# Norm ends with the sums of squares in token rows, a 128x2 root and reciprocal, and a spread by TensorE

## The chip, the cores and the metric

The kernel runs on one core of a Trainium2 chip. Its time is the device time of one launch in microseconds (us). Five engines work side by side: TensorE (PE for its matmuls, PEld for its weight loads), VectorE (DVE), ScalarE (ACT), GpSimd (POOL) and SyncE (SP), which here issues the weight transfers.

## What is computed

Two stacks of two layers each work on 256 tokens of width 1024. The first is a macaron block: a feed-forward part, a token mixer of three branches, a second feed-forward part, each closed by a layer norm; the second is a hybrid attention layer with an RMS norm ahead of the mixer and one ahead of the feed-forward part.

```python
def layer_norm(x, g, b):
    mu = jnp.mean(x32, -1, keepdims=True)
    var = jnp.mean(jnp.square(x32 - mu), -1, keepdims=True)
    return (x32 - mu) * lax.rsqrt(var + LN_EPS) * g + b

# first block, per layer l
y = swiglu_ffn(modulate(h, ...), ...)
h = layer_norm(DN_ALPHA * h + MACARON_WEIGHT * mod[:, 0, 2] * y, ln_g[l, 0], ln_b[l, 0])
y = hybrid_token_mixer(modulate(h, ...), ...)
h = layer_norm(DN_ALPHA * h + mod[:, 1, 2] * y, ln_g[l, 1], ln_b[l, 1])
y = swiglu_ffn(modulate(h, ...), ...)
h = layer_norm(DN_ALPHA * h + MACARON_WEIGHT * mod[:, 2, 2] * y, ln_g[l, 2], ln_b[l, 2])

# second block, per layer
inv = lax.rsqrt(jnp.mean(x32 * x32, axis=-1, keepdims=True) + EPS)   # rmsnorm, twice a layer
```

## The kernel before

All activations lie transposed: the 1024 channels in 8 tiles of 128 rows, the 256 tokens in columns, so `m.h`, `m.u` and `m.ac` are 128 x 8 x 256. Weights stream from memory through a ring of nine 128x1024 chunks. Each chunk is split into a high part (ScalarE, L1030 and L2279) and a low part (VectorE L1394 or POOL L1879 and their like), the activations too, and TensorE makes each product from three passes (`product3`, L444 to L446). Every engine has its own written-out program; semaphores order them.

A norm has to sum over channels, which lie in rows. Before the change `accumulate_ones` (L529) multiplies a 128x128 matrix filled with 1/1024 by each of the 8 tiles of 128x256, so that the mean of every token appears in all 128 rows of a 128x256 PSUM tile. For a layer norm this is done twice: for the mean of `m.h`, and, after VectorE has subtracted it (`centre`, L1434) and ScalarE has squared the result (L1093), for the mean square. Then ScalarE takes the root of the 128x256 tile (L1097), VectorE its reciprocal (`inverse_root`, L1438, into `m.rs_h`) and goes on to `enter` (L1407), which multiplies each tile by gain and `m.rs_h` into `m.u`; ScalarE makes the high part of it (L1041), VectorE the low part (L1416), and TensorE begins the products of the next stage with the tiles in that order (`up_first`, or the same loop in the mixer). Later in the stage `whole_h` (L1421) uses `m.rs_h` again.

There are three such layer norms per layer of the first block, numbered in the code by k: norm 0 after the first feed-forward part (it leads into the mixer), norm 3 after the mixer, norm 4 after the second feed-forward part. The layer norm inside the mixer (k = 1) and its RMS norm (k = 2) aren't touched. After norm 0 TensorE has 32 matmuls of its own to do at once, `modulation_rows` (L488); ahead of a feed-forward part it puts zeros into four PSUM banks (L544, L2228). In the second block `rms` does the same without a mean: squares (L2291, L2295), TensorE (L1989), root (L2297), reciprocal (L2505), products of u (L2508). It runs twice per layer (k = 0 ahead of the mixer, k = 1 ahead of the feed-forward part). So ten norm ends are touched in all: six layer norms and four RMS norms. The last layer norm of the first block and the first RMS norm of the second follow on one another without matrix work between; VectorE there finishes `m.h` (L1849, L1852) for both.

Of the kernel before, what the change touches and what calls it, by code (L numbers as in the profile page):

```python
# [38 lines left out]
NF2 = FF2 // P  # L39
# [82 lines left out]
MIX2 = E_BR  # L122
# [104 lines left out]
class Stream:  # L227
# [25 lines left out]
    sq=40, var=5, sd=5, sg=8, glu=8, copied=23, aconv=8, xconv=16, xsilu=16, kpe=2, rotp=12, rope=12,  # L253
    gelu=1, kc1=1, kcr=1, kc2=1, kcmp=1, vb=1, vbc=1, anrs=8, anorm=8, pv=8, outsg=3, gcopy=24, outm=24, dtexp=1, dtv=1,
    dtt=1, dttc=1, acs=1, acsc=1, xt=4, xdt=4, cb=4, cbm=4, bc=16, ee=16, arg=16, mm=16, yh=16, ysil=8, bnorm=8,
    cs=2, csr=2, cmx=2, cex=2, cp=2, ct=2, ptc=2, sc=16, nmx=16, ex=16, pr=16, tr=16, ptt=16, oc=4, vtt=2)
SIGNALS2 = dict(
    usq=16, uvar=2, usd=2, copied=11, hsq=4, hvar=9, hsd=9, qn=5, rotp=5, rope=5, dup=1,
    dupc=1, fexp=1, mt=1, rt=1, mtc=1, qk=4, qkm=4, bc=4, me=4, arg=4, ee=4, mm=4, num=4, absd=4, hh=4, hm=4,
    sc=4, nmx=4, ex=4, pr=4, tr=4, ptt=4, pv=4, oc=2, gcopy=8, outsg=1, outm=8, relu=NF2, hid=NF2, hidhi=NF2, hidlo=NF2, xres=8,  # L260
    umod=16, uhi=16, ulo=16, hi=2 * NF2 + MIX2, lo=NF2, lo_g=NF2 + MIX2, vtt=1, vtc=1)

SHARED = ("umod", "uhi", "ulo", "copied", "arg", "ee", "mm", "sc", "ex", "pr", "vtt")

# [10 lines left out]
def memory(nc, ctx):  # L275
# [221 lines left out]


def tensor1(nc, t, m, sem, stream, ada):
    ps, con = m.ps, m.con_of  # L500
# [3 lines left out]
    def layer(l):  # L504
# [26 lines left out]

        def layer_norm(at, src, sq, mu_bank, var_bank, resid_k):
            accumulate_ones(mu_bank, src, resid_k[0], resid_k[1], con("mean")).then_inc(sem["mu"], 1)
            rms(at[0], sq, var_bank)

        def rms(k, sq, bank):
            accumulate_ones(bank, sq, "sq", 8 * k, con("mean")).then_inc(sem["var"], 1)
# [49 lines left out]

        ffn(0, C_FFN0)
        layer_norm((0,), m.h, m.u, 4, 5, ("resid", 0))
        modulation_rows(t, mm, m, ada, ada.group(l, 1))  # L590

# [387 lines left out]
        for n in range(8):  # L979
# [6 lines left out]
            j += 1  # L986
        layer_norm((3,), m.h, m.u, 0, 1, ("resid", 8))


        ffn(1, C_FFN1)  # L990
        layer_norm((4,), m.h, m.u, 4, 5, ("resid", 16))

# [21 lines left out]
def scalar1(nc, a, m, sem, stream, ada, par_source, aside, con_source, con_b, next_hi):  # L1014
# [4 lines left out]
    def layer(l):  # L1019
# [68 lines left out]

        def squares(k, src, dst, signal, k0, var_bank, park=False):

            for n in range(ND):
                a.wait_ge(sem[signal], at(signal, k0 + n + 1))
                act(dst[:, n], src[:, n], ACT.Square).then_inc(sem["sq"], 1)  # L1093
            if park:
                a.dma_start(aside, src).then_inc(sem["aside"], 16)
            a.wait_ge(sem["var"], at("var", k + 1))
            act(m.sd, ps[:, var_bank, 0:S], ACT.Sqrt, bias=con("eps", 1)).then_inc(sem["sd"], 1)  # L1097

        if l == 0:
            first_highs(C_FFN0)  # L1100
        ffn(0, C_FFN0)
        squares(0, m.ac, m.u, "cent", 0, 5, park=True)
        high_u(1, m.uhi)
# [272 lines left out]
def vector1(nc, v, m, sem, stream, ada, squared):  # L1376
# [4 lines left out]
    def layer(l):  # L1381
# [22 lines left out]
        def enter(i, src):  # L1404

            for n in range(ND):
                stt(m.u[:, n], src[:, n], m.entry[:, 32 * i + n:32 * i + n + 1], m.rs_h[:], ALU.mult, ALU.mult)\  # L1407
                    .then_inc(sem["umod"], 1)
                if n >= 1:
                    low_of_u(i, n - 1)  # L1410
            low_of_u(i, ND - 1)

        def low_of_u(i, n):
            v.wait_ge(sem["uhi"], at("uhi", 8 * i + n + 1))
            hi = (m.uhi if i == 1 else m.uhi_ffn)[:, n]
            stt(m.ulo[:, n], m.u[:, n], m.entry[:, 32 * i + 8 + n:32 * i + 9 + n], hi, ALU.add, ALU.subtract)\  # L1416
                .then_inc(sem["ulo"], 1)
# [13 lines left out]
        def centre(k, src, bank_, k0, dst=None):  # L1431
            v.wait_ge(sem["mu"], at("mu", k + 1))
            for n in range(ND):
                tt((src if dst is None else dst)[:, n], src[:, n], ps[:, bank_, 0:S], ALU.subtract).then_inc(sem["cent"], 1)  # L1434

        def inverse_root(k, rs=m.rs):
            v.wait_ge(sem["sd"], at("sd", k + 1))
            nc.vector.reciprocal(rs, m.sd)  # L1438
            v.drain()

        def norm(at, bank_, dst=None):

            centre(at[0], m.h, bank_, 0, dst)
            inverse_root(at[1], m.rs_h[:])

# [102 lines left out]

        norm((0, 0), 4, m.ac)
        enter(1, m.ac)  # L1550
# [282 lines left out]
        residual(8, 1, lambda n: ps[:, bank(8 + n), 0:S], lambda n: v.wait_ge(done, done_at(C_WO + n)), lows)  # L1833
        norm((2, 3), 0)
        ffn(1, C_FFN1, keep_last, (lambda c: first_low(2, c)) if l + 1 < DEPTH else (lambda c: None))
        norm((3, 4), 4)

# [10 lines left out]
    for n in range(ND):  # L1848
        stt(m.h[:, n], m.h[:, n], m.ln_last[:, n:n + 1], m.rs_h[:], ALU.mult, ALU.mult).then_inc(sem["whole"], 1)  # L1849
    for n in range(ND):  # L1850
# [116 lines left out]
def tensor2(nc, t, m, sem, stream, pairs, con_b):  # L1967
# [4 lines left out]
    def layer(l):  # L1972
# [13 lines left out]
        def rms(k):  # L1986
            for n in range(ND):
                t.wait_ge(sem["usq"], at("usq", 8 * k + n + 1))
                last = mm(ps[:, 0, 0:S], con("mean"), m.sq[:, n], start=n == 0, stop=n == ND - 1)  # L1989
            last.then_inc(sem["uvar"], 1)  # L1990

# [274 lines left out]
def scalar2(nc, a, m, sem, stream, whole):  # L2266
# [4 lines left out]
    def layer(l):  # L2271
# [14 lines left out]
        def rms(k):  # L2286
            for n in range(ND):
                if k == 0 and l == 0:

                    a.wait_ge(whole, DEPTH * SIGNALS1["whole"] + n + 1)  # L2290
                    act(m.sq[:, n], m.h[:, n], ACT.Square, bias=m.ln_last[:, 8 + n:9 + n]).then_inc(sem["usq"], 1)  # L2291
                    continue
                if n % 2 == 0:
                    a.wait_ge(sem["xres"], at("xres", n // 2 + 1 if k == 1 else n // 2 - 3))
                act(m.sq[:, n], m.h[:, n], ACT.Square).then_inc(sem["usq"], 1)  # L2295
            a.wait_ge(sem["uvar"], at("uvar", k + 1))
            act(m.sd, ps[:, 0, 0:S], ACT.Sqrt, bias=con("eps2", 1)).then_inc(sem["usd"], 1)  # L2297

# [190 lines left out]
def vector2(nc, v, m, sem, stream, pairs, con_b):  # L2489
# [4 lines left out]
    def layer(l):  # L2494
# [442 lines left out]
```

## Time and profile before

| | us |
|---|---|
| median of 3 runs | 2737.66 (2734.34 to 2740.24) |
| the profiled execution | 2727.87 |
| its span on the core | 2726.2 |
| TensorE matmuls busy in the span | 2572.6 (94%) |
| VectorE, ScalarE, POOL busy | 1800.0, 1183.8, 997.0 |
| mean granted TensorE clock | 0.981 |

Busy time of TensorE is not time at its peak: matmuls overlap, and a weight load or a matmul of one column counts as busy as well. The granted clock is 1.00 at 2.4 GHz and 0.50 at 1.2 GHz. A float32 matmul is recorded as two passes, and the counts below are passes.

### The profile page before, as it was taken

To read this page: it belongs to the slowest core of one execution; us is meant where nothing else is said; L and a number is where in the kernel's file an instruction comes from. 1 tells how busy PE (TensorE), PEld (TensorE's weight loads), DVE (VectorE), ACT (ScalarE), POOL (GpSimd) and SP (SyncE) were. 2 spreads that over 40 slices of the span, in tenths; PEclk is the share of its full clock that TensorE was granted. 3 is DMA by queue.
4 is the path that set the end of the run, shared out by engine and by line. 5 is a ranking of instruction groups with operands and counts; after the bars stand their busy time and mean duration, and the time that the engine had idled before them with its cause. 6 is when DMAs were issued, how large, how long until landed. Compare 5 with 4: busy or idle time off the path is not lost.

```text
span 2726.2 us, 50411 instructions
## 1 busy us (share of the span) xinstructions
PE 2572.6 (94%) x19239; PEld 2425.7 (89%) x19244; DVE 1800.0 (66%) x2798; ACT 1183.8 (43%) x1991; POOL 997.0 (37%) x588
## 2 busy tenths in 40 slices
PE   3999998999999989999889999999998999998999
PEld 3999997888889989989888878998977999977999
DVE  6774799566375686559985753775754676754576
ACT  2444455245244454444452542444542444542444
POOL 2433985300033233368670000333640244640243
PEclk9999998899999999999989999999999999999999
DMA  8785763333377667767533325775433566433564
GB/s 323 258 267 182 262 215 111 105 101 111 122 246 250 181 244 265 238 217 233 177 112 92 99 93 180 265 242 147 147 109 109 155 188 182 147 109 109 154 185 132
DMA packets 131486, 481.27 MB, mean 177 GB/s; under 512 B 14848, under 2 KB 14848, under 8 KB 130560
## 3 DMA queue, kind: packets, MB, share of 16 engines
q1 hardware_dynamic: 107280, 389.12, 46.0%
q0 software_dynamic: 23040, 83.90, 8.5%
q10 hardware_dynamic: 1008, 6.06, 0.6%
q8 instruction: 110, 1.80, 0.3%
q14 instruction: 48, 0.39, 0.1%
HBM read 475.87 MB, written 3.15 MB: 176 GB/s over the span
## 4 chain that ended last, share of the span: by engine, by line
PE 75%; DVE 14%; ACT 3%; POOL 3%; DVEq 2%; issue 1%; DMA 0%; SPq 0%; ACTq 0%; POOLq 0%
PE ps L444 18%; PE ps L446 18%; PE ps L445 17%; PE ps L677 5%; DVE ps L1571 5%; PE ps L2219 2%; PE ps L984 2%; DVEq L1576 2%; PE ps L529 2%; POOL ring_parts L1879 1%; POOL eb L1931 1%; PE ps L2185 1%; DVE ps L1531 1%; PE ps L477 1%; PE ps L904 1%
## 5 line engine op out<-in xcount | busy, mean ns | idle before, releaser
L445 PE MATMUL ps<-u_parts,high 128*128 128x256 f32 x3840 | 1092.7, 285 | 0.0
L445 PEld LDWEIGHTS ps<-u_parts,high 128*128 128x128 f32 x3840 | 741.8, 193 | 0.4
L1030 ACT ACTIVATE high<-ring 128x1024 fp32r<-128x1024 f32 x437 | 460.1, 1056 | 408.9 <-PE ps L446 336.1
L444 PE MATMUL ps<-ac_parts,high 128*128 128x256 f32 x1920 | 550.8, 287 | 24.1 <-DVE u_parts L1416 13.7
L446 PE MATMUL ps<-ac_parts,ring_parts 128*128 128x256 f32 x1920 | 546.4, 285 | 0.0
L444 PE MATMUL ps<-h_parts,high 128*128 128x256 f32 x1360 | 395.9, 291 | 30.9 <-POOL ring_parts L1879 29.3
L1884 POOL TENSOR_TENSOR ring_parts<-ring,high 128x1024 fp32r<-128x1024 f32 x88 | 225.4, 2561 | 474.4 <-ACT high L1030 474.4
L444 PEld LDWEIGHTS ps<-ac_parts,high 128*128 128x128 f32 x1920 | 367.3, 191 | 30.4 <-issue 21.6
L446 PE MATMUL ps<-h_parts,ring_parts 128*128 128x256 f32 x1360 | 387.4, 285 | 0.0
L1879 POOL TENSOR_TENSOR ring_parts<-ring,high 128x1024 fp32r<-128x1024 f32 x138 | 331.5, 2411 | 131.0 <-ACT high L1030 129.7
L446 PEld LDWEIGHTS ps<-ac_parts,ring_parts 128*128 128x128 f32 x1920 | 365.7, 190 | 0.0
L1394 DVE TENSOR_TENSOR ring_parts<-ring,high 128x1024 fp32r<-128x1024 f32 x176 | 217.8, 1239 | 215.3 <-ACT high L1030 191.2
L444 PE MATMUL ps<-pt_parts,high 128*128 128x256 f32 x1216 | 342.5, 282 | 1.5 <-DVE pt_parts L1464 1.5
L445 PE MATMUL ps<-pt_parts,high 128*128 128x256 f32 x1216 | 340.6, 280 | 0.0
L446 PE MATMUL ps<-pt_parts,ring_parts 128*128 128x256 f32 x1216 | 340.6, 280 | 0.0
L444 PEld LDWEIGHTS ps<-h_parts,high 128*128 128x128 f32 x1360 | 263.6, 194 | 40.3 <-POOL ring_parts L1879 30.1
L2704 POOL TENSOR_TENSOR ring_parts<-ring,high 128x1024 fp32r<-128x1024 f32 x64 | 153.8, 2403 | 379.6 <-ACT high L2279 379.5
L2279 ACT ACTIVATE high<-ring 128x1024 fp32r<-128x1024 f32 x195 | 206.1, 1057 | 169.9 <-PE ps L446 116.4
L446 PEld LDWEIGHTS ps<-h_parts,ring_parts 128*128 128x128 f32 x1360 | 263.6, 194 | 0.0
L1860 POOL DMA_DIRECT2D xc<-ada_dram x64 | 34.9, 546 | 562.0 <-DVE u L1407 534.4
L446 PEld LDWEIGHTS ps<-pt_parts,ring_parts 128*128 128x128 f32 x1216 | 231.6, 190 | 0.0
L444 PEld LDWEIGHTS ps<-pt_parts,high 128*128 128x128 f32 x1216 | 228.7, 188 | 2.1 <-DVE pt_parts L1464 2.1
(435 smaller groups left out, 4676.0 us busy)
## 6 DMA issues: line engine op xcount, KB each, us to landing
ring<-stream_dram SPq DMA_DIRECT2D x736, 512.0 KB, 3.6
xc<-ada_dram POOLq DMA_DIRECT2D x84, 512.0 KB, 5.8
z<-ada_dram POOLq DMA_DIRECT2D x36, 512.0 KB, 7.0
qr<-ada_dram POOLq DMA_DIRECT2D x36, 512.0 KB, 6.5
h_aside<-ac ACTq DMA_DIRECT2D x2, 1024.0 KB, 3.8
eb<-ada_dram POOLq DMA_DIRECT2D x4, 512.0 KB, 5.3
h<-h_aside ACTq DMA_DIRECT2D x2, 1024.0 KB, 5.7
conb<-con_dram ACTq DMA_DIRECT2D x1, 1088.0 KB, 6.3
```

The lines of the kernel that those rows point to most:

```text
L444: mm(out, hi, xh, start=start, stop=False, **kw)
L445: mm(out, hi, xl, start=False, stop=False, **kw)
L446: return mm(out, lo, xh, start=False, stop=stop, **kw)
L529: last = mm(ps[:, bank, 0:S], ones, src[:, n], start=n == 0, stop=n == ND - 1)
L677: last = mm(out, chunk_tile(m, i, k), src[:, k], start=k == 0, stop=k == 7)
L1030: act(high_of(m, i), chunk_of(m, i), ACT.Copy).then_inc(made, 1)
L1394: tt(low_of(m, i), chunk_of(m, i), high_of(m, i), ALU.subtract).then_inc(sem["lo"], 1)
L1571: stt(sums(n), src[:, n, k:k + S], par(w, n * taps + k), sums(n), ALU.mult, ALU.add)
L1879: nc.gpsimd.tensor_tensor(low_of(m, i), chunk_of(m, i), high_of(m, i), ALU.subtract)\
L1884: nc.gpsimd.tensor_tensor(low_of(m, i), chunk_of(m, i), high_of(m, i), ALU.subtract)\
L2279: act(high_of(m, i), chunk_of(m, i), ACT.Copy).then_inc(sem["hi"], 1)
L2704: nc.gpsimd.tensor_tensor(low_of(m, i), chunk_of(m, i), high_of(m, i), ALU.subtract)\
```

## The change

The sums of squares are turned round. TensorE now loads a 128x128 half of each squared tile as its stationary operand and moves one column of 1/1024 through it; after 8 tiles the mean square of 128 tokens stands in 128 rows of one column, and two such columns (in two PSUM banks) hold all 256 tokens. ScalarE takes the root of 128x2 and VectorE the reciprocal of 128x2 into `m.rs_col`. To bring it into all rows with the tokens in columns, TensorE multiplies each column, read as 128 equal columns, by the identity, into a 128x256 half of a PSUM bank. VectorE waits for that and reads it from PSUM in `enter`, in the last products of the first block and in `rms`. Two semaphores are new (`root` from VectorE to TensorE, `rooted` back). In the first block a copy of the 128x256 tile into `m.rs_h` is added ahead of the last low part, for `whole_h`. The modulation rows and the zeros of the PSUM banks stay where they are in TensorE's program, and so come behind its wait for the reciprocal.

```diff
+def column_sums_of_squares(t, mm, m, sq, bank, ready):
+    for n in range(ND):
+        ready(n)
+        for a in range(2):
+            last = mm(m.ps[:, bank + a, 0:1], sq[:, n, a * P:(a + 1) * P], m.con_of("mean", 1), start=n == 0, stop=n == ND - 1)
+    return last
+
+def root_in_all_rows(mm, m, out):
+    for a in range(2):
+        last = mm(out[:, a * P:(a + 1) * P], m.rs_col[:, a:a + 1].to_broadcast([P, P]), m.con_of("ident"), start=True, stop=True)
+    return last
...
-        def layer_norm(at, src, sq, mu_bank, var_bank, resid_k):
+        def layer_norm(k, nth, src, sq, mu_bank, resid_k):
             accumulate_ones(mu_bank, src, resid_k[0], resid_k[1], con("mean")).then_inc(sem["mu"], 1)
-            rms(at[0], sq, var_bank)
+            column_sums_of_squares(t, mm, m, sq, 5, lambda n: t.wait_ge(sem["sq"], at("sq", 8 * k + n + 1)))\
+                .then_inc(sem["var"], 1)
+            t.wait_ge(sem["root"], at("root", nth + 1))
+            root_in_all_rows(mm, m, ps[:, 5, S:2 * S]).then_inc(sem["rooted"], 1)
...
             a.wait_ge(sem["var"], at("var", k + 1))
-            act(m.sd, ps[:, var_bank, 0:S], ACT.Sqrt, bias=con("eps", 1)).then_inc(sem["sd"], 1)
+            act(m.sd_col, ps[:, 5:7, 0], ACT.Sqrt, bias=con("eps", 1)).then_inc(sem["sd"], 1)
...
         def enter(i, src):
+            given = i == 0 and l == 0
             for n in range(ND):
-                stt(m.u[:, n], src[:, n], m.entry[:, 32 * i + n:32 * i + n + 1], m.rs_h[:], ALU.mult, ALU.mult)\
-                    .then_inc(sem["umod"], 1)
+                stt(m.u[:, n], src[:, n], m.entry[:, 32 * i + n:32 * i + n + 1], m.rs_h[:] if given else ps[:, 5, S:2 * S],
+                    ALU.mult, ALU.mult).then_inc(sem["umod"], 1)
                 if n >= 1:
                     low_of_u(i, n - 1)
+            if not given:
+                nc.vector.tensor_copy(m.rs_h[:], ps[:, 5, S:2 * S])
             low_of_u(i, ND - 1)
...
-        def norm(at, bank_, dst=None):
-            centre(at[0], m.h, bank_, 0, dst)
-            inverse_root(at[1], m.rs_h[:])
+        def column_root(k, nth):
+            v.wait_ge(sem["sd"], at("sd", k + 1))
+            nc.vector.reciprocal(m.rs_col, m.sd_col).then_inc(sem["root"], 1)
+            v.wait_ge(sem["rooted"], at("rooted", nth + 1))
+        def norm(k, nth, bank_, dst=None):
+            centre(k[0], m.h, bank_, 0, dst)
+            column_root(k[1], nth)
...
         def rms(k):
-            for n in range(ND):
-                t.wait_ge(sem["usq"], at("usq", 8 * k + n + 1))
-                last = mm(ps[:, 0, 0:S], con("mean"), m.sq[:, n], start=n == 0, stop=n == ND - 1)
-            last.then_inc(sem["uvar"], 1)
+            column_sums_of_squares(t, mm, m, m.sq, (6, 0)[k], lambda n: t.wait_ge(sem["usq"], at("usq", 8 * k + n + 1)))\
+                .then_inc(sem["uvar"], 1)
+            t.wait_ge(sem["root"], at("root", k + 1))
+            root_in_all_rows(mm, m, ps[:, (6, 5)[k], S:2 * S]).then_inc(sem["rooted"], 1)
```

## Rows read from the trace of the kernel before

**Rows 1.** The page: share of the span by engine on the chain of waits.
```profile
PE 75%; DVE 14%; ACT 3%; POOL 3%; DVEq 2%; issue 1%; DMA 0%; SPq 0%; ACTq 0%; POOLq 0%
```

**Rows 2.** Timeline at norm 3, layer 0: start us, duration us, instruction, [idle before <- releaser].
```profile
759.83 3.72 PE L529 MATMUL ps<-u,con 128*128 128x256 f32 x16 [0.96 <-ACT u L1093]
...
763.59 0.47 ACT L1097 ACTIVATE st<-ps,con 128x256 f32<-128x256 f32 x1 [0.19 <-PE ps L529]
764.09 1.75 DVE L1438 RECIPROCAL rs_h<-st 128x256 f32<-128x256 f32 x1 [2.45 <-ACT st L1097]
...
764.34 0.81 PE L544 MATMUL ps<-zero 128*128 128x512 bf16 x3 [0.79 <-ACT st L1097]
765.92 0.88 DVE L1407 SCALAR_TENSOR_TENSOR u<-h,entry,rs_h 128x256 f32<-128x256 f32 x2
...
767.61 0.36 PE L444 MATMUL ps<-ac_parts,high 128*128 128x256 f32 x1 [2.46 <-DVE u_parts L1416]
```

**Rows 3.** Timeline, end of that stage's first products, and both instants in layer 1.
```profile
775.98 1.28 ACT L1060 ACT_TABLE_LOAD   x1
...
1692.43 1.75 DVE L1438 RECIPROCAL rs_h<-st 128x256 f32<-128x256 f32 x1 [2.45 <-ACT st L1097]
...
1703.11 1.28 ACT L1060 ACT_TABLE_LOAD   x1
```

**Rows 4.** Timeline after norm 0, layer 0: modulation rows, and the first conversion after products.
```profile
255.31 1.93 PE L488 MATMUL ps<-xc,cvec 128*32 128x256 f32 x32
...
265.53 1.06 ACT L1030 ACTIVATE high<-ring 128x1024 fp32r<-128x1024 f32 x1 [1.33 <-PE ps L446]
```

**Rows 5.** Timeline at the first RMS norm of the second block: its reciprocal.
```profile
1908.95 1.75 DVE L2505 RECIPROCAL st<-st 128x256 f32<-128x256 f32 x1
```

**Rows 6.** Groups by line and shape: busy us, mean ns of one | idle before.
```profile
L1429 DVE SCALAR_TENSOR_TENSOR h<-ps,mod,h 128x256 f32<-128x256 f32 x48 | 20.6, 478 | 32.4 <-PE ps L984 26.8 <-PE ps L446 5.6
L1797 DVE RECIPROCAL small<-small 128x4 f32<-128x4 f32 x32 | 5.4, 170 | 0.8 <-ACT eb L1274 0.8
L1645 DVE COPY vb<-ps 32x256 f32<-32x256 f32 x8 | 3.4, 420 | 0.4 <-PE ps L729 0.3
L2394 ACT ACTIVATE small<-small 128x4 f32<-128x4 f32 x8 | 1.7, 213 | 0.0
```

**Rows 7.** Timeline in the mixer, layer 0: matmuls of one column and of 128 columns.
```profile
509.82 3.96 PE L687 MATMUL ps<-con,cmp 128*128 128x1 f32 x32
...
520.05 1.09 PE L766 MATMUL ps<-con,xc 128*128 128x128 f32 x8
```

**Rows 8.** Stretches: from:to, length, busy us (count) of PE, PEld, DVE, ACT, POOL, then clock.
```profile
509.80:512.80 3.00, 3.00 (x28) 2.98 (x27) 1.07 (x3) 3.00 (x3) 0.00 (x0) 1.00 0.36 142
...
513.40:516.40 3.00, 3.00 (x9) 2.46 (x10) 0.00 (x0) 0.02 (x1) 0.00 (x0) 0.50 0.02 5
...
494.90:496.00 1.10, 1.10 (x10) 1.10 (x11) 1.02 (x2) 0.00 (x0) 1.10 (x1) 1.00 0.62 142
496.20:500.80 4.60, 4.60 (x23) 4.60 (x23) 4.34 (x4) 0.00 (x0) 3.32 (x2) 0.50 0.59 191
...
769.20:772.50 3.30, 3.30 (x17) 3.30 (x17) 3.12 (x9) 2.04 (x4) 1.77 (x4) 0.50 0.96 375
...
1697.60:1701.00 3.40, 3.40 (x28) 3.31 (x28) 3.22 (x9) 2.04 (x4) 1.85 (x4) 1.00 0.97 388
1908.10:1912.30 4.20, 0.00 (x0) 0.01 (x1) 3.97 (x8) 1.29 (x3) 0.00 (x0) 1.00 0.00 0
1912.70:1916.00 3.30, 3.30 (x17) 3.30 (x17) 3.30 (x10) 1.99 (x5) 0.00 (x0) 0.50 0.00 0
...
2131.20:2134.40 3.20, 3.11 (x13) 3.06 (x14) 2.66 (x8) 1.40 (x4) 0.00 (x0) 0.50 0.00 0
2316.50:2318.70 2.20, 0.00 (x0) 0.00 (x0) 1.69 (x1) 0.47 (x1) 0.00 (x0) 1.00 0.00 0
2318.90:2325.60 6.70, 5.23 (x24) 5.26 (x25) 6.05 (x16) 3.32 (x8) 0.00 (x0) 0.50 0.00 0
```

More of the change, by code:

```diff
@@ L255 @@
     dtt=1, dttc=1, acs=1, acsc=1, xt=4, xdt=4, cb=4, cbm=4, bc=16, ee=16, arg=16, mm=16, yh=16, ysil=8, bnorm=8,
-    cs=2, csr=2, cmx=2, cex=2, cp=2, ct=2, ptc=2, sc=16, nmx=16, ex=16, pr=16, tr=16, ptt=16, oc=4, vtt=2)
+    cs=2, csr=2, cmx=2, cex=2, cp=2, ct=2, ptc=2, sc=16, nmx=16, ex=16, pr=16, tr=16, ptt=16, oc=4, vtt=2, root=3, rooted=3)
 SIGNALS2 = dict(
@@ L260 @@
     sc=4, nmx=4, ex=4, pr=4, tr=4, ptt=4, pv=4, oc=2, gcopy=8, outsg=1, outm=8, relu=NF2, hid=NF2, hidhi=NF2, hidlo=NF2, xres=8,
-    umod=16, uhi=16, ulo=16, hi=2 * NF2 + MIX2, lo=NF2, lo_g=NF2 + MIX2, vtt=1, vtc=1)
-SHARED = ("umod", "uhi", "ulo", "copied", "arg", "ee", "mm", "sc", "ex", "pr", "vtt")
+    umod=16, uhi=16, ulo=16, hi=2 * NF2 + MIX2, lo=NF2, lo_g=NF2 + MIX2, vtt=1, vtc=1, root=2, rooted=2)
+SHARED = ("umod", "uhi", "ulo", "copied", "arg", "ee", "mm", "sc", "ex", "pr", "vtt", "root", "rooted")
 def at2(l, name, k):
@@ L370, in memory @@
     m.aexp = small[:, 468:469]
+    m.sd_col, m.rs_col = small[:, 469:471], small[:, 471:473]
     m.dtw = pt[0:16, 0:1280].rearrange("p (k t) -> p k t", k=5)
@@ L588, in layer @@
         ffn(0, C_FFN0)
-        layer_norm((0,), m.h, m.u, 4, 5, ("resid", 0))
+        layer_norm(0, 0, m.h, m.u, 4, ("resid", 0))
         modulation_rows(t, mm, m, ada, ada.group(l, 1))
@@ L986, in layer @@
             j += 1
-        layer_norm((3,), m.h, m.u, 0, 1, ("resid", 8))
+        layer_norm(3, 1, m.h, m.u, 0, ("resid", 8))
         ffn(1, C_FFN1)
-        layer_norm((4,), m.h, m.u, 4, 5, ("resid", 16))
+        layer_norm(4, 2, m.h, m.u, 4, ("resid", 16))
     for g in range(2):
@@ L1087, in ffn, with squares @@
                 later_high(i)
-        def squares(k, src, dst, signal, k0, var_bank, park=False):
+        def squares(k, src, dst, signal, k0, park=False):
             for n in range(ND):
@@ L1101, in layer @@
         ffn(0, C_FFN0)
-        squares(0, m.ac, m.u, "cent", 0, 5, park=True)
+        squares(0, m.ac, m.u, "cent", 0, park=True)
         high_u(1, m.uhi)
@@ L1318, in layer @@
             a.dma_start(m.conb[:, 0:CON2["all"]], con_source).then_inc(con_b, 16)
-        squares(3, m.h, m.u, "cent", 16, 1)
+        squares(3, m.h, m.u, "cent", 16)
         ffn(1, C_FFN1)
@@ L1323, in layer @@
             a.dma_start(m.par[:], par_source[l + 1]).then_inc(sem["par"], 16)
-        squares(4, m.h, m.u, "cent", 24, 5)
+        squares(4, m.h, m.u, "cent", 24)
     a.dma_start(m.par[:], par_source[0]).then_inc(sem["par"], 16)
@@ L1547, in layer @@
         ffn(0, C_FFN0, keep_first, lambda c: None)
-        norm((0, 0), 4, m.ac)
+        norm((0, 0), 0, 4, m.ac)
         enter(1, m.ac)
@@ L1833, in layer @@
         residual(8, 1, lambda n: ps[:, bank(8 + n), 0:S], lambda n: v.wait_ge(done, done_at(C_WO + n)), lows)
-        norm((2, 3), 0)
+        norm((2, 3), 1, 0)
         ffn(1, C_FFN1, keep_last, (lambda c: first_low(2, c)) if l + 1 < DEPTH else (lambda c: None))
-        norm((3, 4), 4)
+        norm((3, 4), 2, 4)
     for g in range(2):
@@ L1848, in vector1 @@
     for n in range(ND):
-        stt(m.h[:, n], m.h[:, n], m.ln_last[:, n:n + 1], m.rs_h[:], ALU.mult, ALU.mult).then_inc(sem["whole"], 1)
+        stt(m.h[:, n], m.h[:, n], m.ln_last[:, n:n + 1], ps[:, 5, S:2 * S], ALU.mult, ALU.mult)\
+            .then_inc(sem["whole"], 1)
     for n in range(ND):
@@ L2296, in rms @@
             a.wait_ge(sem["uvar"], at("uvar", k + 1))
-            act(m.sd, ps[:, 0, 0:S], ACT.Sqrt, bias=con("eps2", 1)).then_inc(sem["usd"], 1)
+            b = (6, 0)[k]
+            act(m.sd_col, ps[:, b:b + 2, 0], ACT.Sqrt, bias=con("eps2", 1)).then_inc(sem["usd"], 1)
         def high_u(i, dst):
@@ L2504, in rms @@
             v.wait_ge(sem["usd"], at("usd", k + 1))
-            nc.vector.reciprocal(m.rs, m.sd)
-            v.drain()
+            nc.vector.reciprocal(m.rs_col, m.sd_col).then_inc(sem["root"], 1)
+            v.wait_ge(sem["rooted"], at("rooted", k + 1))
             for n in range(ND):
-                stt(m.u[:, n], m.h[:, n], par(gain, n), m.rs, ALU.mult, ALU.mult).then_inc(sem["umod"], 1)
+                stt(m.u[:, n], m.h[:, n], par(gain, n), ps[:, (6, 5)[k], S:2 * S], ALU.mult, ALU.mult).then_inc(sem["umod"], 1)
                 if n >= 1:
```

## Prediction

> **What bounds the kernel now.** I read the chain of waits first: three quarters of the span lie on TensorE and 14% on VectorE, and the DMA queues hold nothing [rows 1]. So time that is won or lost where TensorE waits comes through to the end, and what is saved on the two other engines beside busy TensorE does not. Next the timeline around one norm end [rows 2]: TensorE's sums of squares (L529) run 3.72 us, ScalarE's root 0.47, VectorE's reciprocal 1.75, then the first products wait until ScalarE and VectorE have made the high and low parts of u: the first one starts at 767.61, 1.7 us after the first product of u on VectorE (L1407, 765.92). All of this is in series, and it happens at ten norm ends. I sort them by what lies around: three lead into a feed-forward stage (norm 3 of both layers, norm 4 of layer 0); two lead into the mixer (norm 0); two stand in the middle of the second block's layers; one opens the second block's second layer; and one pair follows without matrix work between, where the first block ends and the second begins. Last I read the granted clock [rows 8], since TensorE sets the end and runs at one of two levels.
>
> **The parts at full clock.** Sums of squares: 8 matmuls of 256 columns (16 passes, 3.72 us) become 16 matmuls that load 128x128 squares and move one column, 32 passes. The nearest row is L687, which also loads 128x128 and moves one column: 32 passes took 3.96 us [rows 7]. So the sums get 0.24 us longer, not shorter; ScalarE's squares are not late, TensorE is. (Below zero: at the pace of 0.11 us in the L711 stretch [rows 8] they would take 3.6.) Root: 0.47 to 0.21, from the 128x4 row L2394 [rows 6], -0.26. Reciprocal: 1.75 to 0.17, from the 128x4 row L1797, -1.58, and the drain behind it (0.08, from 764.09 + 1.75 to 765.92) goes.
>
> Added is a step through TensorE. VectorE signals and then waits; only the products of u stand behind it, so nothing else is held. TensorE's first pass comes 0.28 us after the release, as the L544 pass after the root (763.59 + 0.47 to 764.34) [rows 2]. The two matmuls are 4 passes of 128 columns: L766 takes 1.09 us for 8 [rows 7], so some 0.6. With 0.05 to VectorE that is +0.95. The products of u now read PSUM; L1429 does so in 0.478 us [rows 6], and two of L1407 without it take 0.88 [rows 2], a pace of 0.40 and a last one of 0.48, so nothing. Sum for one norm end: 0.24 - 0.26 - 1.58 - 0.08 + 0.95 = -0.73.
>
> At the norm ends of the first block a copy of the 128x256 result is put ahead of the last low part: 0.42 us by L1645 [rows 6]. Part of it lies in VectorE's wait for ScalarE; I take 0.2 of the range 0 to 0.42. It hides where TensorE is behind.
>
> The four zeroing matmuls (L544, 0.81 us) stand behind the new step in TensorE's queue. They had 2.5 us of cover before the first product and still have 0.8: nothing. The modulation rows (L488) stand behind it too, and there they matter. Today they start at 255.31, straight after the sums, and fill the wait; ScalarE's next conversion, released by the last of the first 48 product passes, comes at 265.53 [rows 4], and the products until then are paced by VectorE, not by TensorE. After the change they start 0.24 + 0.05 + 0.21 + 0.05 + 0.17 + 0.28 + 0.47 = 1.5 us later, end near 260.5 (64 passes, 32 in 1.93), and 48 passes at 0.121 (28 in 3.4 us [rows 8]) end at 266.3: 0.8 us later than now, not earlier.
>
> At the pair, the second reciprocal (1908.95) shows no idle time of VectorE before it [rows 5]: it waits for its own queue, so the shorter root brings nothing there and the longer sums cost nothing: -1.58 - 0.08 + 0.95 = -0.7, as for the first.
>
> Full clock in all: 3 x (-0.5) + 2 x 0.8 + 2 x (-0.7) - 0.7 - 1.4 = **-3.4 us**.
>
> **The clock.** This decides. TensorE's one-column passes keep it "busy", but look at L687: its 32 passes begin at 509.82 with PE at 3.00 of 3.00 us and clock 1.00, and from 513.40 the clock is 0.50, while TensorE had never paused [rows 7, 8]. L711 (60 columns) shows the same: 1.00 up to 496.00, 0.50 from 496.20, busy throughout. What went before a fall each time is a stretch without wide passes, idle or not: an idle one shows it at 2316.50, after the 256-column sums had ended, with the fall by 2318.90; and at 1908.10 to 1912.30 an idle stretch was still at 1.00 [rows 8]. So falls came 2.2 to over 4.2 us after the last wide pass; I take 3.3.
>
> After the change every norm end has such a stretch: 0.96 us of wait for the first square [rows 2], 3.96 of one-column sums, then 1.2 to the step through TensorE, which itself is 0.6 us of 128 columns. That is 5 to 6 us without a wide pass, at ten places. Today wide sums fill 3.7 us of it, and the clock falls only at five of them (low stretches at 769.20, 1912.70, 2131.20 with one like it at 2540.80, and 2318.90 [rows 8]).
>
> Price of a fall. One-column or narrow passes go from 0.11 to 0.20 us (10 in 1.10, 23 in 4.60 us, L711 [rows 8]), so each us of sums left costs 0.82 more. The step through TensorE: 0.62 times 28/17, +0.4. Wide passes: 17 in 3.3 us against 28 in 3.4 [rows 8], a loss of 0.38 of the time at the low level; where work resumed at the low level it stayed so from 2318.90 to 2325.60, with TensorE busy for 5.23 us of it. I take 3.4 us of low products (1.3 lost), up to 5.3 (2.0).
> - Feed-forward three: sums end 4.9 after the last wide pass, 1.6 left: 1.3 + 0.4 + 0.3 (zeroing takes the first part, and VectorE's pace hides some) = 2.0, in all 6.0.
> - Mixer two: 1.3 + 0.4 + 1.3 = 3.0, in all 6.0; TensorE is behind here, nothing hides it.
> - Middle two: sums start at once, 0.7 left: 0.5 + 0.4 + 0.2 = 1.1, in all 2.2 (three products per tile keep up with VectorE even when slow).
> - Second layer's head: the first square comes 1.5 after, 2.2 left: 1.8 + 0.4 + 1.3 = 3.5.
> - The pair: 1.3 + 0.4; then all second sums at 0.20, 6.4 for 3.96, of which VectorE's queue and the shorter root cover 0.6: 1.8; 0.4 + 1.3: 5.2.
>
> Sum 22.9. A fall that takes much of the sums ends sooner and leaves more of the products at full level, so these exclude one another in part: I take four fifths, **+18** (12 if all falls come after the sums, 30 if early and long).
>
> Today's five falls are in the time already and are given back in this count. The clearest: from reciprocal to ScalarE's next table load 11.9 us with the fall (764.09 to 775.98), 10.7 in the same stage of layer 1 without (1692.43 to 1703.11) [rows 2, 3]: 1.2. The others by the loss of 0.38: the second layer's head 5.23 us of products, 2.0; the pair one fall of the length at 769.20, 1.3; the two middle ones, where three products per tile are hidden by VectorE even when slow, 0.3 each: **-5**.
>
> Total: -3.4 + 18 - 5 = +9.6 us. The profiled execution took 2727.87 (span 2726.2), so 2737.5 for the same; the median of the runs lies 9.8 above it at 2737.66, so the forecast is **2747 us**. The bounds of the clock term alone give +4 to +22, 2741 to 2760.
>
> **The rivals.**
> 1. The other side: the clock doesn't fall on one-column passes when they come in a burst this short, so the gain stays and today's falls go as well, since the idle time of a norm end shrinks from 4.1 us (763.55 to 767.61) to two pieces of some 0.8, before the step through TensorE and after the zeroing. Then -3.4 - 5 = -8.4, 2729. It decides at one point: whether the clock is 1.00 at the end of the sums. For it speaks that only stretches longer than the sums are seen to end in a fall under full busy time; against it L687, of just this form and length. Chance 0.12. The Trainium skill, "TensorE: Matmul & The Clock Gate", section "Why this matters for your kernels", asks that TensorE have no long idle gaps between bursts of matmuls; by that rule this rival would win, for the engine is less idle than before. The L687 rows disagree: no idle time, and a fall.
> 2. The falls come, but late and short: the sums are spared, VectorE's pace hides the slow products at five norm ends, and the rest cancels the gain: 0 to +5, about 2740. For it: today's falls at the middle norms cost nearly nothing. Chance 0.2.
> 3. The sums stall, because sixteen matmuls add to the same two columns: if each pass waited for the whole of the one before, at half the pace, they take 8 us, +4 at ten places, 2785. Against it: L711 adds 16 times to the same columns at 0.11 per pass. Chance 0.03.
>
> **How the numbers follow.** The forecast's chance is 0.65; what a measurement of this kernel can tell from no change is about 0.2%, 5.5 us. Slower by more than that takes the forecast and rival 3: 0.68; within it rival 2 and a little of rival 1: 0.22; faster 0.10. The range reaches from 2733 (most of rival 2 and some of rival 1) to 2760.
>
> **What would show it.** Clock 0.50 in or right after the sums at most of the ten norm ends, its mean below 0.981; passes of the new sums near 0.12 us at first and 0.20 after the fall; root and reciprocal near 0.21 and 0.17; the modulation rows 1.5 us later. If the clock stays at 1.00 there, the forecast is wrong and rival 1 holds; if it falls and the time is the same, the mistake is in what hides it.

## The result, and the profile after

The changed kernel takes 2745.32 us in the median of 20 runs (2736.36 to 2753.76), the kernel before, beside it, 2736.45 (20 runs, 2728.82 to 2742.18). The ratio is 1.003 with a 95% interval of 1.0018 to 1.0042: slower by 0.2 to 0.4%. The forecast was 2747. The profiled execution took 2737.06 us, span 2735.4, against 2727.87 and 2726.2 before, a difference of 9.2 where 9.6 was forecast. The changed kernel's profiled execution lies near the low end of its 20 runs, and that of the kernel before lies 1 us below all 20 of its own.

The mean granted clock and, from the page, the chain that ended last by engine [rows 1]:

```profile
core 0: 2735.4 us, clock 0.970
```

```profile
PE 76%; DVE 13%; POOL 3%; ACT 3%; DVEq 2%; issue 1%; DMA 0%; SPq 0%; ACTq 0%; POOLq 0%
```

TensorE has one hundredth more of the chain, VectorE one less, and the mean clock went from 0.981 to 0.970. The timeline at norm 3 of layer 0, the place of [rows 2] and [rows 3] (start us, duration us, instruction, idle time before it and who ended it):

```profile
760.30 2.73 DVE L1459 TENSOR_TENSOR h<-h,ps 128x256 f32<-128x256 f32 x8 [2.97 <-PE ps L547]
761.23 4.64 PE L506 MATMUL ps<-con,u 128*128 128x1 f32 x32 [0.96 <-ACT u L1114]
765.90 0.26 ACT L1118 ACTIVATE small<-ps,con 128x2 f32<-128x2 f32 x1 [1.11 <-PE ps L506]
766.20 0.17 DVE L1469 RECIPROCAL small<-small 128x2 f32<-128x2 f32 x1 [3.16 <-ACT small L1118]
766.42 1.22 PE L513 MATMUL ps<-con,small 128*128 128x128 f32 x4 [0.55 <-DVE small L1469]
767.43 1.91 PE L565 MATMUL ps<-zero 128*128 128x512 bf16 x4
767.68 0.87 DVE L1430 SCALAR_TENSOR_TENSOR u<-h,entry,ps 128x256 f32<-128x256 f32 x2 [1.31 <-PE ps L513]
...
778.03 0.39 ACT L1081 ACTIVATE pt<-ps 128x256 f32<-128x256 f32 x1
```

Root and reciprocal shrank to 0.26 and 0.17 us. But the sums (L506) took 4.64 instead of 3.72, the step through TensorE (L513) 1.22, and the four zeroing matmuls (L565) 1.91; the 0.81 of [rows 2] counts three of the four, which take 1.03 at full clock (e1_wide_sums, below). From the end of the sums (765.87) to the first product of u (767.68) 1.8 us pass, against 2.4 before. The stretches at the norm ends (from:to, length, busy us with count of PE, PEld, DVE, ACT, POOL, then granted clock, DMA share, GB/s):

```profile
255.30:258.60 3.30, 3.20 (x24) 1.92 (x28) 1.80 (x6) 0.91 (x2) 0.00 (x0) 0.50 0.31 124
763.90:770.60 6.70, 6.12 (x24) 4.55 (x24) 2.90 (x8) 2.73 (x6) 2.14 (x4) 0.50 0.12 15
975.50:982.20 6.70, 6.12 (x23) 4.55 (x23) 4.79 (x13) 3.17 (x7) 0.00 (x0) 0.50 0.40 158
1183.75:1190.40 6.65, 6.10 (x41) 4.57 (x44) 2.28 (x7) 2.69 (x5) 0.00 (x0) 0.50 0.38 160
...
1904.00:1924.30 20.30, 16.50 (x74) 15.77 (x74) 10.46 (x33) 8.26 (x20) 0.00 (x0) 0.50 0.00 0
2136.10:2142.70 6.60, 6.05 (x23) 4.59 (x24) 3.25 (x10) 2.09 (x6) 0.00 (x0) 0.50 0.06 24
2327.20:2337.30 10.10, 7.97 (x36) 7.62 (x37) 6.25 (x17) 3.58 (x9) 0.00 (x0) 0.50 0.01 2
```

Norm 3 of layer 1 (1695.75 to 1702.40) and the middle of the second block's layer 1 (2545.70 to 2552.30) are like those of layer 0, also at 0.50. At every norm end TensorE now stands at 0.50, its lower level, for 3 to 10 us, at the pair for 20; before it did so at five of the ten, for 3 to 7 us. TensorE is busy through most of it.

### The profile page after: what moved, and what is told of

Same layout as the page of the kernel before. It is cut to its first block, busy times and chain, and to the rows that moved or that the text cites. A ratio compares the mean times of both kernels' runs of the same rounds, so it can differ in the third digit from the quotient of the medians.

```text
span 2735.4 us, 50811 instructions
## 1 busy us (share of the span) xinstructions
PE 2600.8 (95%) x19444; PEld 2451.8 (90%) x19444; DVE 1784.2 (65%) x2803; ACT 1182.4 (43%) x1991; POOL 996.0 (36%) x588
## 3 DMA queue, kind: packets, MB, share of 16 engines
q8 instruction: 112, 1.84, 0.3%
## 4 chain that ended last, share of the span: by engine, by line
PE 76%; DVE 13%; POOL 3%; ACT 3%; DVEq 2%; issue 1%; DMA 0%; SPq 0%; ACTq 0%; POOLq 0%
PE ps L445 18%; PE ps L447 17%; PE ps L446 17%; PE ps L698 5%; DVE ps L1602 5%; PE ps L2251 2%; PE ps L1005 2%; DVEq L1607 2%; PE ps L506 2%; POOL ring_parts L1911 1%; POOL eb L1963 1%; PE ps L2217 1%; DVE ps L1562 1%; PE ps L478 1%; PE ps L547 1%
```

## The experiments

Two measures serve all of them: the median beside the kernel before on the same chip, and, in the one profiled execution, the length of each norm end, from VectorE's first subtraction of the mean (the second block's later three: its last residual) to ScalarE's first activation of the products behind. At norm 3 above that is 760.30 to 778.03, 17.7 us. The nine lengths (the pair counts as one) add up to 155.6 before and 164.8 after: the difference is the whole 9.2 us of the span. The stretches between them differ too, one by 2.7 us, but longer and shorter ones cancel. A fall is a change of the granted clock from 1.00 to 0.50. Theory A is the prediction's: one-column passes let TensorE's clock fall.

### e1_wide_sums

```diff
-            last = mm(m.ps[:, bank + a, 0:1], sq[:, n, a * P:(a + 1) * P], m.con_of("mean", 1), start=n == 0, stop=n == ND - 1)
+            last = mm(m.ps[:, bank + a, 0:P], sq[:, n, a * P:(a + 1) * P], m.con_of("mean"), start=n == 0, stop=n == ND - 1)
```

> The changed kernel with one difference: each of the sixteen matmuls of the sums of squares moves 128 columns of the mean constant instead of one; ScalarE still reads column 0 of the result. Theory A (one-column passes let TensorE's clock fall): the weight loads already set the pace, so the sums take 3.7 to 4.0 us at full clock, the clock stays 1.00 through sums and step, and what remains is the change without falls: -3.4 us for the parts and up to -5 for the falls of the kernel before that go, so 2728 to 2734, 0.1 to 0.3% below the kernel before and 0.4 to 0.6% below the changed kernel. Theory B (idle time makes the clock fall, what the passes move does not matter): idle times are as in the changed kernel, the falls stay, 2745. Theory C (the clock is a bystander; the longer chain of steps costs the 9 us): clock up, time still 2745.

Measured: 2725.8 us, ratio to the kernel before 0.9963 (0.9949 to 0.9977). Timeline at norm 3 of layer 0, and stretches as above: those sums, the 6 us behind them, and one that is low:

```profile
762.11 3.84 PE L506 MATMUL ps<-con,u 128*128 128x128 f32 x32 [0.96 <-ACT u L1114]
...
766.28 0.17 DVE L1469 RECIPROCAL small<-small 128x2 f32<-128x2 f32 x1 [2.36 <-ACT small L1118]
766.50 0.71 PE L513 MATMUL ps<-con,small 128*128 128x128 f32 x4 [0.55 <-DVE small L1469]
767.05 1.03 PE L565 MATMUL ps<-zero 128*128 128x512 bf16 x4
767.25 0.87 DVE L1430 SCALAR_TENSOR_TENSOR u<-h,entry,ps 128x256 f32<-128x256 f32 x2 [0.81 <-PE ps L513]
```

```profile
762.11:765.95 3.84, 3.84 (x32) 3.65 (x32) 1.81 (x6) 3.55 (x8) 0.00 (x0) 1.00 0.02 4
766.00:772.00 6.00, 4.63 (x32) 3.85 (x32) 4.73 (x13) 3.10 (x7) 3.93 (x8) 1.00 0.43 134
...
2323.80:2327.00 3.20, 3.20 (x17) 3.20 (x16) 3.20 (x10) 1.91 (x5) 0.00 (x0) 0.50 0.02 5
```

The loads, their number and the waits are those of the changed kernel; TensorE still idles 0.96 us ahead of the sums and 0.55 ahead of the step. Only what each pass moves is different, and the clock stays at 1.00. Low stretches are left behind the pair (1917.5) and at the second layer's head (2323.8 above). The norm ends add up to 146.5, 18.3 less than in the changed kernel. Theory A holds; B and C, which gave 2745, fall. That the time is 2 us under A's range goes back to the parts, below.

### e2_fill_idle

```diff
+def fill(mm, m, bank, count):
+    for _ in range(count):
+        mm(m.ps[:, bank, :], m.zero[:, 0:P], m.zero[:], start=True, stop=True, skip_group_check=True)
...
             accumulate_ones(mu_bank, src, resid_k[0], resid_k[1], con("mean")).then_inc(sem["mu"], 1)
+            fill(mm, m, 7, 4)
...
+            fill(mm, m, 7, 2)
             t.wait_ge(sem["root"], at("root", nth + 1))
...
+            fill(mm, m, (4, 7)[k], 2)
             t.wait_ge(sem["root"], at("root", k + 1))
```

> The changed kernel with its one-column sums kept and TensorE's waits filled with 512-column matmuls on zeros (no part of the result): four in the wait for the first square and two in the wait for the reciprocal at the first block's five norm ends, two in the wait for the reciprocal at the second block's. Theory A: the sums are still a stretch of 4 us without a wide pass, but it starts 0.8 us later, so most falls come later in it or behind it: the clock is still 0.50 at the end of the sums or in the step at most places, and a third to a half of the loss comes back: 2738 to 2744. Theory B: TensorE is never idle for long around the sums, so the clock holds: 2729 to 2733.

Measured: 2735.81 us, ratio 0.9994 (0.9984 to 1.0004). At norm 3 of layer 0, timeline and the stretches of the sums before and from the fall:

```profile
759.26 1.03 PE L520 MATMUL ps<-zero 128*128 128x512 bf16 x4
760.39 4.79 PE L506 MATMUL ps<-con,u 128*128 128x1 f32 x32
765.04 1.01 PE L520 MATMUL ps<-zero 128*128 128x512 bf16 x2
```

```profile
760.39:762.70 2.31, 2.31 (x21) 2.31 (x21) 1.81 (x6) 2.29 (x8) 0.00 (x0) 1.00 0.04 7
762.90:769.60 6.70, 6.68 (x25) 4.60 (x26) 2.59 (x7) 2.73 (x5) 1.82 (x4) 0.50 0.06 17
```

TensorE has no idle time around these sums (6.68 of 6.70 us busy), and the clock falls all the same, here and at each of the other norm ends. So theory B, that idle time makes the fall, doesn't explain the changed kernel. The time lies outside both forecasts: 9.5 us came back between the medians, more than A's 2738 to 2744 allows and less than B's 2729 to 2733 asks. The profiled norm ends account for half of that: they add up to 160.1, 4.6 less than in the changed kernel, and at four of the places the low stretch is 3.4 us shorter. Where the other half comes from isn't shown.

### e3_wide_rows

```diff
+        rows = lambda k0, k1: modulation_rows(t, mm, m, ada, ada.group(l, 1), k0, k1)
-        layer_norm(0, 0, m.h, m.u, 4, ("resid", 0))
-        modulation_rows(t, mm, m, ada, ada.group(l, 1))
+        layer_norm(0, 0, m.h, m.u, 4, ("resid", 0), lambda: rows(0, 2), lambda: rows(2, 4))
+        rows(4, ND)
```

The first of the two functions is called ahead of the sums, the second between the sums and the wait for the reciprocal.

> As e1_wide_sums, and at the mixer's two norm ends the modulation rows are split: a quarter in the wait for the first square, a quarter in the wait for the reciprocal, half behind the step through TensorE, where all of them stand in the changed kernel. By the prediction's step, TensorE is behind at these two ends, because the rows start 1.5 us later than before the change: with half of them done early the mixer's first 48 product passes start about 1.9 us sooner and each of the two ends gains 0.8 to 1.5 us over e1_wide_sums, in all 1.6 to 3 us. Rival: VectorE's products of u pace these passes anyway, and the split gains under 0.5 us in all.

Measured: 2722.68 us, ratio 0.994 (0.9926 to 0.9954). TensorE at norm 0 of layer 0, and ScalarE's first conversion behind it:

```profile
249.66 1.07 PE L489 MATMUL ps<-xc,cvec 128*32 128x256 f32 x16
250.69 3.84 PE L506 MATMUL ps<-con,u 128*128 128x128 f32 x32
254.46 1.07 PE L489 MATMUL ps<-xc,cvec 128*32 128x256 f32 x16
255.46 0.71 PE L513 MATMUL ps<-con,small 128*128 128x128 f32 x4
256.10 1.07 PE L489 MATMUL ps<-z,cvec 128*32 128x256 f32 x16
...
263.98 1.06 ACT L1054 ACTIVATE high<-ring 128x1024 fp32r<-128x1024 f32 x1 [1.35 <-PE ps L447]
```

The mixer's two norm ends take 16.58 and 16.59 us, in e1_wide_sums 17.68 and 17.67: 1.1 each. TensorE is behind there, as the prediction said, and the rows are what it is behind with. By time alone the kernel can't be told from e1_wide_sums, since the intervals overlap. Of its norm ends' sum (142.7, 3.8 less than in e1_wide_sums) the edit explains these 2.2 us; most of the rest is the second layer's head, which no edit touched and which had no fall in this execution (14.83 us for 16.33).

### e4_before_fill

```diff
         def rms(k, sq, bank):
             accumulate_ones(bank, sq, "sq", 8 * k, con("mean")).then_inc(sem["var"], 1)
+            if k >= 3:
+                fill(mm, m, 7, 12)
...
             last.then_inc(sem["uvar"], 1)
+            fill(mm, m, 7, 16)
```

> The kernel before, unchanged but for 512-column matmuls on zeros (no part of the result) behind the sums of squares, in the wait for root and reciprocal, where there are no modulation rows: twelve at the first block's norm ends into a feed-forward stage and into the second block, sixteen at the second block's. By the prediction's count, the kernel before loses 5 us to falls that come in these waits: if so, the clock holds at 1.00 in the products behind them and the time falls by 4 to 5 us, to 2732 (0.15 to 0.2% below the kernel before). Rival: the products after these waits are paced by VectorE, so that a fall costs nothing: the same time within 1 us, with a higher mean clock.

Measured: 2729.87 us, ratio 0.999 (0.9977 to 1.0004), so the time alone can't tell it from the kernel before. The profile can. Stretches: norm 3 of layer 0 (in [rows 8] at 0.50) and the second layer's head:

```profile
764.42:781.60 17.18, 15.65 (x99) 12.93 (x100) 12.32 (x26) 10.80 (x20) 4.28 (x8) 1.00 0.47 175
2316.29:2332.09 15.80, 13.87 (x88) 11.25 (x89) 8.56 (x19) 8.27 (x19) 4.12 (x2) 1.00 0.14 40
```

No fall is left at any norm end, and their sum is 150.2, 5.4 less than before. So in the kernel before, with its 256-column sums, filling the waits was enough to keep the clock there, and the rival, that a fall costs nothing, doesn't hold for the length of the norm ends.

### e5_wide_middle

```diff
     for n in range(ND):
         ready(n)
+        if n == 4:
+            fill(mm, m, spare, 2)
```

> The changed kernel, its sums still one column wide, with two 512-column matmuls on zeros (no part of the result) put between the fourth and the fifth square's matmuls at every norm end. They take 0.43 us of TensorE's path at each place, 4 us in all at ten. Theory A, as the prediction put it (a fall follows a stretch without wide passes of 2.2 to 4.2 us): the two stretches that are left, 0.96 + 1.9 us and 2.0 + 1.2 us, are at the short end, so the falls vanish at half or more of the places and come later at the others: 9 to 14 us come back and 4 are paid, 2735 to 2740. Rival (what counts is how much of the passes over the whole norm end is narrow, whatever lies between): falls as in the changed kernel, and 4 us more: 2749.

Measured: 2748.56 us, ratio 1.0048 (1.0034 to 1.0063). TensorE at the end of the second block's layer 0 and at the head of layer 1, then the stretch at norm 3 of layer 0:

```profile
2145.44 1.84 PE L508 MATMUL ps<-con,eb 128*128 128x1 f32 x16
2147.35 0.38 PE L522 MATMUL ps<-zero 128*128 128x512 bf16 x1
2147.57 2.75 PE L508 MATMUL ps<-con,eb 128*128 128x1 f32 x16
...
2336.95 1.95 PE L508 MATMUL ps<-con,eb 128*128 128x1 f32 x16 [1.51 <-ACT eb L2335]
2338.97 0.38 PE L522 MATMUL ps<-zero 128*128 128x512 bf16 x1
2339.19 3.18 PE L508 MATMUL ps<-con,eb 128*128 128x1 f32 x16
```

```profile
769.40:779.40 10.00, 9.19 (x36) 7.49 (x38) 3.79 (x11) 4.18 (x9) 2.93 (x6) 0.50 0.15 41
```

The rival's 2749 came. The 16 passes ahead of the zero matmuls take 1.84 and 1.95 us, the 16 right behind them 2.75 and 3.18: so the clock fell while these ran, within a microsecond of two 512-column matmuls (the rows show one of the two). At four other places it had fallen ahead of them, at two it fell 1.2 and 1.7 us after them, and it fell at eight of the nine in all. The profiled norm ends add up to 174.0, 9.3 more than in the changed kernel.

### e6_wide_rows_fill

```diff
         def rms(k):
+            if k == 0:
+                fill(mm, m, 4, 4)
...
+            fill(mm, m, (4, 7)[k], 3)
             t.wait_ge(sem["root"], at("root", k + 1))
...
+            fill(mm, m, (4, 7)[k], 3)
```

> e3_wide_rows (wide sums, modulation rows split) with 512-column matmuls on zeros (no part of the result) in TensorE's waits at the second block's norm ends: four ahead of the sums of the layer's first norm, three in the wait for the reciprocal and three between the step through TensorE and the first products. In e1_wide_sums and e3_wide_rows the clock still falls behind the pair, and in e1_wide_sums at the second layer's head: 1 to 1.5 us each by the norm ends that did not fall. Theory A: these two falls go, 1 to 3 us under e3_wide_rows: 2720 to 2722, 0.5 to 0.6% under the kernel before. Rival: the zero matmuls stand in the way of the path and cost what they save: 2722 to 2725.

Measured: 2718.96 us, ratio 0.9943 (0.9927 to 0.9959). Its pair and its second layer's head:

```profile
1894.13:1915.04 20.91, 17.88 (x137) 15.78 (x139) 14.75 (x43) 12.13 (x28) 0.25 (x1) 1.00 0.00 1
2307.73:2322.56 14.83, 13.23 (x101) 11.49 (x101) 6.95 (x19) 8.05 (x19) 4.13 (x2) 1.00 0.14 43
```

The falls are gone and the pair takes 20.91 us (22.30 in e3_wide_rows); the head had no fall in e3_wide_rows either and stays at 14.83. By time it can't be told from e3_wide_rows, the intervals overlap. It beats both kernels of this study.

### e8_half_wide

```diff
+            c = (1, P)[a]
-            last = mm(m.ps[:, bank + a, 0:1], sq[:, n, a * P:(a + 1) * P], m.con_of("mean", 1), start=n == 0, stop=n == ND - 1)
+            last = mm(m.ps[:, bank + a, 0:c], sq[:, n, a * P:(a + 1) * P], m.con_of("mean", c), start=n == 0, stop=n == ND - 1)
```

> The changed kernel with every second matmul of the sums of squares 128 columns wide (those for the second 128 tokens) and the others one column as before; loads, order and count are the same. Theory A, as the prediction put it (a fall follows a stretch without wide passes): no such stretch is left, the clock holds at 1.00 through the sums as in e1_wide_sums, and the time is that kernel's, 2726 to 2730. Rival (the falls go by how much the passes move, not by how long the last wide one is past): half of the movement is gone, falls come at some of the ten norm ends, later than in the changed kernel: 2733 to 2741.

Measured: 2733.48 us (2727.14 to 2748.18), ratio 1.0002 (0.9987 to 1.0016). Stretches at norm 3 of layer 0 and of layer 1 and at the second layer's head:

```profile
766.40:782.60 16.20, 13.81 (x106) 12.87 (x108) 10.94 (x27) 10.59 (x20) 4.28 (x8) 1.00 0.50 183
1696.30:1703.00 6.70, 5.91 (x23) 4.34 (x23) 2.99 (x8) 2.67 (x6) 2.07 (x4) 0.50 0.15 27
2321.00:2334.40 13.40, 11.27 (x50) 10.71 (x51) 5.84 (x17) 4.80 (x14) 1.80 (x1) 0.50 0.05 19
```

Falls at three of the nine places, none at six: the rival again. At norm 3 the same code kept the clock in one layer and lost it in the other, and the times of this kernel scatter by 21 us.

## Why the prediction was right, and where it was not

The lengths of the norm ends split the 9.2 us. "No falls" is e4_before_fill for the kernel before; for the changed one e1_wide_sums, at the pair e6_wide_rows_fill and at the head e3_wide_rows.

| norm end | before | before, no falls | after | after, no falls | the parts | falls before | falls after |
|---|---|---|---|---|---|---|---|
| mixer, layer 0 | 17.17 | 17.19 | 19.10 | 17.68 | +0.49 | 0 | 1.42 |
| mixer, layer 1 | 17.18 | 17.19 | 20.49 | 17.67 | +0.48 | 0 | 2.82 |
| norm 3, layer 0 | 18.37 | 17.18 | 17.72 | 16.22 | -0.96 | 1.19 | 1.50 |
| norm 4, layer 0 | 17.18 | 17.18 | 17.68 | 16.21 | -0.97 | 0 | 1.47 |
| norm 3, layer 1 | 17.17 | 17.18 | 17.70 | 16.21 | -0.97 | 0 | 1.49 |
| pair | 24.26 | 22.77 | 27.87 | 20.91 | -1.86 | 1.49 | 6.96 |
| middle, layer 0 | 13.08 | 12.85 | 13.03 | 11.89 | -0.96 | 0.23 | 1.14 |
| head, layer 1 | 18.11 | 15.81 | 18.27 | 14.83 | -0.98 | 2.30 | 3.44 |
| middle, layer 1 | 13.10 | 12.85 | 12.90 | 11.88 | -0.97 | 0.25 | 1.02 |
| sum | 155.6 | 150.2 | 164.8 | 143.5 | -6.7 | 5.4 | 21.3 |

So -6.7 + 21.3 - 5.4 = +9.2, where the prediction had -3.4 + 18 - 5 = +9.6. The direction and the cause were right. That the total is this near owes something to luck: two terms were each 3.3 off, in opposite directions. (The wide sums of the runs without falls are 0.11 us longer than one-column sums at full clock, 3.84 against 3.73, so with those the parts would stand up to 1.1 lower and the falls as much higher.)

**The parts, -3.4 forecast, -6.7 measured.** From the e1_wide_sums rows against [rows 2]: sums 3.84 for 3.72, +0.12 where +0.24 was forecast (the one-column sums at full clock take 3.73, row below, so +0.01); root 0.26, not 0.21; reciprocal 0.17, as forecast. The step through TensorE was mis-sized too: from the reciprocal's end (766.45) to the first product of u (767.25) it takes 0.80, not 0.95. The first pass came 0.05 us after the release, not 0.28, while the passes took 0.71, not 0.62. Together that is 0.12 - 0.21 - 1.58 - 0.08 + 0.80 = -0.95, where -0.73 was forecast. The 0.28 was a misreading of [rows 2]: the row counts three of the four zeroing matmuls. The weight loads of all four are on record in the kernel before, and the first starts 0.05 us after the root's end (763.59 + 0.47), so the first matmul has no record:

```profile
764.11 0.55 PEld L544 LDWEIGHTS ps<-zero 128*128 128x128 bf16 x4 [0.96 <-ACT st L1097]
```

The copy was put at 0.2 and costs about 0.05: from the first product of u to the end of the last low part 7.00 us pass in e1_wide_sums (767.25 to 774.25), 6.95 in the kernel before (765.92 to 772.87). The copy stands in VectorE's wait for ScalarE's last high part:

```profile
773.16 0.51 ACT L1062 ACTIVATE ac_parts<-u,entry 128x256 fp32r<-128x256 f32 x1 [0.28 <-DVE u L1430]
773.44 0.42 DVE L1435 COPY rs_h<-ps 128x256 f32<-128x256 f32 x1
773.77 0.48 DVE L1441 SCALAR_TENSOR_TENSOR u_parts<-u,entry,ac_parts 128x256 fp32r<-128x256 f32 x1
```

Each stretch free of the modulation rows thus gained 0.96 rather than 0.5 or 0.7. That the PSUM operand and the zeroing cost nothing held.

**The modulation rows, +0.8 per mixer forecast, +0.49 measured.** Norm 0 of layer 0 in e1_wide_sums, the rows' start and ScalarE's next conversion [rows 4]:

```profile
256.31 1.93 PE L489 MATMUL ps<-xc,cvec 128*32 128x256 f32 x32
...
265.65 1.06 ACT L1051 ACTIVATE high<-ring 128x1024 fp32r<-128x1024 f32 x1 [2.82 <-PE ps L447]
```

Counted from the stage's first subtraction (250.35 here, 250.73 before) the rows start 1.38 us later than before (forecast 1.5), and the conversion comes 0.50 later. (The prediction's own rows give 260.6 and 266.4 where it has 260.5 and 266.3, so 0.9 rather than 0.8.) So TensorE turned from covered to late at this place as the step said, and e3_wide_rows, which takes the lateness away, gains 1.1 at each of the two.

**The clock, +18 forecast, +21.3 measured.** It falls at all ten norm ends, as forecast. The prices by kind: norms 3 and 4 1.5 each (forecast 2.0), mixer 1.4 and 2.8 (3.0), middle 1.1 and 1.0 (1.1), head 3.4 (3.5), pair 7.0 (5.2). The full sum of the prices, 22.9, was nearer than the four fifths that were taken of it: falls in the sums and falls in the products exclude one another less than assumed, since a fall lasts long enough for both. The pair shows it; its second sums ran low from end to end. In the changed kernel's timeline the sums at norm 0 of layer 0, with the fall only behind them, and these:

```profile
251.12 3.73 PE L506 MATMUL ps<-con,u 128*128 128x1 f32 x32 [0.96 <-ACT u L1114]
...
1911.22 6.99 PE L506 MATMUL ps<-con,eb 128*128 128x1 f32 x32 [1.11 <-ACT eb L2323]
```

32 passes in 6.99 us are 0.22 each, and 0.12 at full clock: the two paces of the prediction were 0.20 and 0.11 to 0.12.

**The falls given back, -5 forecast, -5.4 measured**, and each as forecast: 1.2 at norm 3 (1.2), 1.5 at the pair (1.3), 2.3 at the head (2.0), 0.2 at the middle ones (0.3 each).

**When the clock falls.** This step was wrong. The prediction read from its rows that falls come 2.2 to over 4.2 us after the last wide pass, and took 3.3. The changed kernel alone couldn't show the mistake: its falls came from 2.3 us (the pair, 1901.6 to 1903.9) to 5.1 us (norm 0 of layer 0, 250.2 to 255.3) after the last 256-column pass. But at two places of e5_wide_middle the clock fell within a microsecond of 512-column matmuls, and in e8_half_wide no narrow pass of the sums is further than two passes from one of 128 columns, and falls remain. So the distance to the last wide pass is not by itself what decides. What the runs show in its place is an order: all matmuls of the sums wide, no fall in the sums; every second one, falls at three places; all narrow but for two on zeros in the middle, eight; all narrow, nine of nine. The waits are nearly the same in these four kernels. Each count is from one execution, so eight and nine can't be told apart, and what exactly decides stays open. What was counted on the step, falls at all ten norm ends, came true with the wrong reading of when.

**The rivals.** Rival 1 fell in the changed kernel: the clock is 0.50 at or right behind the end of the sums everywhere. But its 2729 is near the time of e1_wide_sums (2725.8), where its condition holds. The rule that it drew on (the Trainium skill, "TensorE: Matmul & The Clock Gate", section "Why this matters for your kernels", no long idle gaps between bursts) agrees with e4_before_fill, where filling the waits removes the falls, and disagrees with e2_fill_idle, where at norm 3 TensorE is busy for 6.68 of 6.70 us and the clock falls. Taken together, filling the waits was enough where the sums were wide and not where they were one column. (The 4.1 us that rival 1 calls idle hold the four zeroing matmuls, so about 3.0 of them are.) Rival 2 needed the falls to spare the sums and to be cheap: the sums kept their full pace at two norm ends only (norm 0 and norm 4 of layer 0, 3.73 us each), and the falls cost 21.3 us. Rival 3 fell: 32 passes on the same two columns took 3.73 us.

Left open: putting the copy behind the last low part wasn't tried, since nothing there orders it against TensorE's next use of the bank. The falls of the changed kernel are priced from one execution whose time is near the lowest of the 20 runs; in the others they may cost more (next section).

## What to carry to other kernels

Here TensorE was recorded as busy on one-column matmuls and its clock fell all the same: read the granted clock, not the busy share alone. Where the width hardly changes the time, as here (32 passes in 3.84 us with 128 columns, 3.73 with one), try the wider matmul. When a step of a chain is cut short, list what is queued behind the new wait on that engine, and put independent work of that queue (here the modulation rows) into the wait. Two wide matmuls put between narrow ones did not hold the clock here.

## What had not been expected of the hardware

The scatter of the runs goes with the clock. In the 20 runs of the changed kernel the five fastest (2736.4 to 2737.1 us) have a mean granted clock of 0.970, the three slowest (2752.3 to 2753.8) 0.965 or 0.966. Mixer stages that no edit touched also fall to the lower level for longer or shorter in different executions: between norm 0 and norm 3 of layer 1 the profiled executions of the kernels before and after took 491.1 and 491.2 us, that of e1_wide_sums 498.2. A stretch of that mixer in e1_wide_sums (clock 0.58), then in the kernel before (0.83):

```profile
1438.00:1448.00 10.00, 10.00 (x47) 9.35 (x47) 1.66 (x5) 4.22 (x4) 0.00 (x0) 0.58 0.13 48
```

```profile
1438.00:1448.00 10.00, 10.00 (x58) 8.90 (x58) 1.67 (x6) 3.73 (x3) 0.00 (x0) 0.83 0.10 39
```

Those 7 us are why the span of this one execution understates the gain of e1_wide_sums (2724.1 against 2726.2 before), while the median agrees with the norm ends (10.4 us less in the median, 9.1 less in the norm ends). What decides the length of these falls in the mixer from one execution to the next wasn't found.
